# Own tokens and the C chunks first, and the y products of two groups in turn

**Profile.** One profiled execution on the slowest core, in us unless ns is written; L12 is line 12 of the kernel. 1 busy time (PEld: TensorE's weight loads), 2 busy tenths in 40 slices (PEclk: granted clock), 3 DMA queues, 4 the chain that ended last, 5 costly groups with the idle time before them and its releaser, 6 DMA issues.

```text
span 987.8 us, 10642 instructions; the slowest of 8 cores (6.8 to 987.8 us)
## 1 busy us (share of the span) xinstructions
PE 867.0 (88%) x4520; PEld 460.8 (47%) x4520; DVE 328.1 (33%) x524; ACT 233.3 (24%) x332; POOL 46.4 (5%) x97
## 2 busy tenths in 40 slices
PE   3898997999999999999889998969877777778876
PEld 1555665666666666666556653423222222332222
DVE  2345743736746466464465532010000000000001
ACT  2344422534434355342233320001000000000000
POOL 1000000000000000000000000000000000000000
PEclk9999999999999999999899998999999999998999
DMA  8999897688797888888687799999999999999995
GB/s 362 427 425 419 301 342 271 261 317 328 291 349 286 320 333 311 311 305 305 218 321 276 284 361 431 428 426 425 431 425 429 428 427 429 427 429 427 428 429 218
DMA packets 25183, 354.57 MB, mean 359 GB/s; under 512 B 2800, under 2 KB 2800, under 8 KB 3504
## 3 DMA queue, kind: packets, MB, share of 16 engines
q1 hardware_dynamic: 13392, 186.38, 46.4%
q0 software_dynamic: 11744, 167.52, 42.4%
HBM read 353.36 MB, written 0.52 MB: 358 GB/s over the span
## 4 chain that ended last, share of the span: by engine, by line
PE 56%; DMA 37%; DVE 4%; issue 1%; ACT 1%; SPq 0%; DVEq 0%
DMA ring_sb<-weights 37%; PE wide_ps L589 26%; PE tall_ps L626 14%; PE tall_ps L628 7%; PE tall_ps L646 2%; PE turn_ps L548 1%; PE y_ps L726 1%; DVE w_lo_sb L1086 1%; ACT w_hi_sb L803 1%; PE turn_ps L701 1%; PE tall_ps L673 1%; PE tall_ps L675 0%; PE tall_ps L674 0%; PE y_ps L626 0%; PE turn_ps L758 0%
## 5 line engine op out<-in xcount | busy, mean ns | idle before, releaser
L626 PE MATMUL tall_ps<-x_hl_sb,w_hi_sb 128*128 128x512 f32 x640 | 236.7, 411 | 15.4 <-DVE w_lo_sb L1086 15.4
L589 PE MATMUL wide_ps<-ring_sb,x_t_sb 128*64 128x512 f32 (+1 forms) x768 | 162.7, 569 | 43.9 <-DMA ring_sb<-weights 42.4
L1086 DVE TENSOR_TENSOR w_lo_sb<-ring_sb,w_hi_sb 128x1024 fp32r<-128x1024 f32 (+1 forms) x98 | 117.3, 1214 | 196.4 <-ACT w_hi_sb L803 196.0
L628 PE MATMUL tall_ps<-x_hl_sb,w_lo_sb 128*128 128x256 f32 x640 | 182.1, 285 | 0.0
L589 PE MATMUL wide_ps<-ring_sb,x_own_sb 128*64 128x512 f32 x640 | 148.0, 604 | 18.4 <-DMA ring_sb<-weights 18.4
L626 PEld LDWEIGHTS tall_ps<-x_hl_sb,w_hi_sb 128*128 128x128 f32 x640 | 123.1, 192 | 76.2 <-issue 46.7
L803 ACT ACTIVATE w_hi_sb<-ring_sb 128x1024 fp32r<-128x1024 f32 (+1 forms) x98 | 100.6, 1046 | 135.3 <-PE tall_ps L628 60.9
L628 PEld LDWEIGHTS tall_ps<-x_hl_sb,w_lo_sb 128*128 128x128 f32 x640 | 123.6, 193 | 0.0
L589 PEld LDWEIGHTS wide_ps<-ring_sb,x_t_sb 128*64 128x64 f32 x768 | 52.0, 138 | 150.9 <-DMA ring_sb<-weights 73.7
L589 PE MATMUL wide_ps<-ring_sb,hidden_t_sb 128*64 128x512 f32 (+2 forms) x368 | 83.6, 603 | 19.0 <-DMA ring_sb<-weights 18.8
L589 PEld LDWEIGHTS wide_ps<-ring_sb,x_own_sb 128*64 128x64 f32 x640 | 42.8, 138 | 98.8 <-issue 92.3
(11 more groups left out here) (165 smaller groups left out, 555.9 us busy)
## 6 DMA issues: line engine op xcount, KB each, us to landing
ring_sb<-weights SPq DMA_DIRECT2D x85, 2048.0 KB, 18.9
ring_sb<-weights POOLq DMA_DIRECT2D x79, 2048.0 KB, 16.4
x_raw_sb<-x_win SPq DMA_DIRECT2D x1, 2048.0 KB, 8.0
ln_par_sb<-ln_rows SPq DMA_DIRECT2D x1, 2048.0 KB, 17.7
ring_sb<-weights SPq DMA_DIRECT2D x1, 1600.0 KB, 24.3
ring_sb<-weights SPq DMA_DIRECT2D x1, 1024.0 KB, 19.4
ring_sb<-weights POOLq DMA_DIRECT2D x1, 1024.0 KB, 17.8
ring_sb<-weights POOLq DMA_DIRECT2D x1, 512.0 KB, 14.3
```

Source lines behind the costliest of these rows:

```text
L589: mm = pe.matmul(wide(w)[OWN * j:OWN * j + OWN, first:first + n], stationary(w, PER * k + i), weights[:, at:at + n], start=k == 0 and i == ...
L626: pe.matmul(bank, hi[:, cols], x.rearrange("p o t -> p (o t)"), start=m == 0 and k == 0, stop=False, skip_group_check=True)
L628: mm = pe.matmul(bank[:, 0:SEQ], lo[:, cols], x[:, 0, :], start=False, stop=m == 1 and k == KT // 2 - 1, skip_group_check=True)
L1086: V.tensor_tensor(lo_of(chunk_of[chunk])[:, cols], weights[:, cols], w_hi[:, m, 0:n].bitcast(F32), ALU.subtract).then_inc(lo_done, 1)
```

**Starting point.**

- time, median of 3 runs: 990.82 us (990.61 to 995.1)
- profiled execution: 989.49 us, span 987.8 us
- PE / PEld busy: 867.0 us (88%) / 460.8 us
- DVE / ACT busy: 328.1 us / 233.3 us
- DMA: 354.57 MB, mean 359 GB/s
- chain that ended last: PE 56%, DMA 37%, DVE 4%
- of it by line: loads of the ring 37%, L589 26%, L626 14%, L628 7%, L646 2%, L726 1%

**Reference program.**

```python
proj = x @ w_in
z, xbc, dt, q, k, v, ga, gb = jnp.split(proj, IN_SPLITS, axis=-1)
xbc = jax.nn.silu(causal_depthwise_conv(xbc, conv_w, conv_b))   # 4 taps
xs, bm, cm = jnp.split(xbc, (4096, 4096 + 1024), axis=-1)       # 8 groups x 128 of B and of C
y = ssd_chunked(xh, dt, a, bm, cm) + d_skip[:, None] * xh       # 64 heads of 64, 8 groups of 8
y_ssd = rms_norm_by_group(y * silu(z)) * ssd_norm_w
y_att = sliding_window_sink_attention(q, k, v, sinks)
merged = sigmoid(ga) * (y_ssd @ w_pa) + sigmoid(gb) * (y_att @ w_pb)
x = layer_norm(alpha * x + merged @ w_o)
x = layer_norm(alpha * x + swiglu(x))
```

**Change tried.** The list of steps now begins with the eight C chunks and their convolutions, the split of the token window in the middle of them; the six wide chunks that stood first are spread over the eight groups. The own tokens have a load of their own, ahead of all others; the first load of weights is a single chunk, the constants come behind it, and the token window behind the third load. The results for C are kept for all groups, and dt has a tile of its own. The y products of both groups of a pair are issued together, alternating between the two halves of the partitions.

```diff
@@ -76,8 +76,7 @@
 REACH = CONV_TAPS - 1
 PARTS = SSD_GROUPS // QUADS
 PART_K = 2 * KT // PARTS
-FIRST_LIGHTS = 6
-LIGHTS = [13, 13, 13, 13, 12, 12, 11, 11]
+LIGHTS = [14, 14, 14, 13, 13, 12, 12, 12]
 
 
 W_Q, W_Z, W_GA, W_GB, W_PB, W_PA, W_O, W_GU = 0, 2, 6, 8, 10, 12, 14, 16
@@ -139,8 +138,11 @@
             add("wide", w, k, chunk=True)
         at[0] += n
 
-    lights(FIRST_LIGHTS)
-    add("x_split")
+    for g in range(SSD_GROUPS):
+        add("tall", g, 1, chunk=True)
+        add("convolve", g, 1)
+        if g == SSD_GROUPS // 2 - 1:
+            add("x_split")
     add("dt_split")
     add("dt", chunk=True)
     add("kv_split", 0)
@@ -166,8 +168,8 @@
         extra[g, 3].append(("scores_cb", (g,), 1))
         for f in range(4):
             extra[(g, f + 3) if f < 3 else (g + 1, 0)].append(("x_turn", (g, f), 1))
-        extra[g + 1, 2 if g < SSD_GROUPS - 1 else 1].append(("y", (g,), 0))
     for p in range(PARTS):
+        extra[2 * p + 2, 1].append(("y", (p,), 0))
         last = p == PARTS - 1
         extra[2 * p + 2, 1 if last else 3].append(("y_norm", (p,), 0))
         extra[2 * p + 2, 2 if last else 5].append(("y_turn", (p,), 1))
@@ -181,12 +183,13 @@
 
     for g in range(SSD_GROUPS):
         for f in range(FEATS):
-            add("tall", g, f, chunk=True)
-
             following = {0: (g, 2), 1: None, FEATS - 1: (g + 1, 0)}.get(f, (g, f + 1))
+            if f != 1:
+                add("tall", g, f, chunk=True)
             if f and following and following[0] < SSD_GROUPS:
                 add("tall_split", *following)
-            add("convolve", g, f)
+            if f != 1:
+                add("convolve", g, f)
             for kind, details, turns in extra[g, f]:
                 add(kind, *details, turns=turns)
             if f == 0:
@@ -250,7 +253,7 @@
 
     cols = [chunk_cols(kind, details) for kind, c, t, details in chunk_steps]
     total = len(cols)
-    lone = set(range(total - len(LAST_COLS) - 1, total))
+    lone = {0} | set(range(total - len(LAST_COLS) - 1, total))
     loads, held, chunk, at, begin = [], [], 0, 0, 0
     while chunk < total:
         ring, most = RING, LOAD
@@ -340,11 +343,12 @@
         own_terms = sbuf("own_terms", GROUP_HEADS, OWN)
         skip_diag = sbuf("skip_diag", GROUP_HEADS, OWN)
         cb = sbuf("cb", 2, OWN)
+        dt_proj = sbuf("dt_proj", SEQ)
         low = sbuf("low", 2, SEQ)
         proj = sbuf("proj", SEQ)
         conv = sbuf("conv", 2, SEQ)
         b_act = sbuf("b_act", 2, SEQ)
-        c_act = sbuf("c_act", 2, OWN)
+        c_act = sbuf("c_act", SSD_GROUPS, OWN)
         x_act = sbuf("x_act", 2, SEQ)
         z_place = list(place)
         z_act = sbuf("z_act", PARTS, TILE)
@@ -470,6 +474,8 @@
             elif index:
                 wait_chunk(eng, split_chunks[index - 1][1])
 
+        conv_index = {details: n for n, details in enumerate(s[3] for s in steps if s[0] == "convolve")}
+
         def hidden_round(r):
             return sum(HIDDEN_ROUNDS[:r]), HIDDEN_ROUNDS[r]
 
@@ -486,13 +492,16 @@
 
         @block.sync
         def _(sp_eng):
-            sp_eng.dma_start(pack[:], a["pack"]).then_inc(consts_landed, 16)
-            sp_eng.dma_start(x_raw[:].rearrange("p n k t -> p (n k t)"), a["x_win"]).then_inc(x_landed, 16)
+            sp_eng.dma_start(x_own[:].rearrange("p k t -> p (k t)"), a["x_own"]).then_inc(x_own_ready, 16)
             mixer_done = chunk_of["tall", SSD_GROUPS - 1, FEATS - 1]
             params = places[chunk_of["wide", W_PA, 3 * PART_K // PER]][0]
             for n in range(len(loads)):
                 if not by_pool(n):
                     begin_load(sp_eng, n)
+                if n == 0:
+                    sp_eng.dma_start(pack[:], a["pack"]).then_inc(consts_landed, 16)
+                if n == 2:
+                    sp_eng.dma_start(x_raw[:].rearrange("p n k t -> p (n k t)"), a["x_win"]).then_inc(x_landed, 16)
                 if n == params:
 
                     wait_chunk(sp_eng, mixer_done)
@@ -559,8 +568,6 @@
 
             def wide_chunk(c, w, k):
                 last = k == WIDE_CHUNKS[w] - 1
-                if w == W_Q and k == 0:
-                    pe.wait_ge(x_own_ready, 1)
                 if k == 0 and w >= 2 and w not in (W_O, W_O + 1, W_DOWN, W_DOWN + 1):
                     wait_wide_taken(pe, w - 2)
                 if w == W_PB and k == 0:
@@ -632,10 +639,12 @@
                 mm.then_inc(chunk_used, 1)
 
             def tall_chunk(c, g, f):
-                n = FEATS * g + f
-                if n < 2:
-                    pe.wait_ge(kv_taken, n + 1)
-                else:
+                n = conv_index[g, f]
+                if n == 0:
+                    pe.wait_ge(x_own_ready, 16)
+                elif n in (SSD_GROUPS, SSD_GROUPS + 1):
+                    pe.wait_ge(kv_taken, n - SSD_GROUPS + 1)
+                elif n > 1:
                     pe.wait_ge(proj_taken, n - 1)
                 bank = tall_ps[:, n % 2, :]
                 if f == 1:
@@ -660,10 +669,12 @@
                     pe.wait_ge(consts_made, 3)
                     begin_turn(t)
                     for m in range(2):
-                        mm = pe.transpose(turn(t)[:, SSD_HEADS * m:SSD_HEADS * (m + 1)], proj[0:SSD_HEADS, P * m:P * (m + 1)],
+                        mm = pe.transpose(turn(t)[:, SSD_HEADS * m:SSD_HEADS * (m + 1)], dt_proj[0:SSD_HEADS, P * m:P * (m + 1)],
                                           ident[0:SSD_HEADS, 0:SSD_HEADS])
                     mm.then_inc(turn_done, 1)
                 elif kind == "kv":
+                    if details[0] == 0:
+                        pe.wait_ge(proj_taken, SSD_GROUPS)
                     for m in range(2):
                         k = 2 * details[0] + m
                         hi, lo = split_half(m, "kv", *details)
@@ -702,29 +713,30 @@
                               start=True, stop=True).then_inc(turn_done, 1)
                 elif kind == "scores_cb":
                     g = details[0]
-                    pe.wait_ge(conv_act, FEATS * g + 2)
+                    pe.wait_ge(conv_act, conv_index[g, 0] + 1)
                     begin_turn(t)
                     for m in range(2):
-                        mm = pe.matmul(turn(t)[:, OWN * m:OWN * m + OWN], b_act[:, g % 2, P * m:P * m + P], c_act[:, g % 2, :],
+                        mm = pe.matmul(turn(t)[:, OWN * m:OWN * m + OWN], b_act[:, g % 2, P * m:P * m + P], c_act[:, g, :],
                                        start=True, stop=True)
                     mm.then_inc(turn_done, 1)
                 elif kind == "x_turn":
                     g, f = details
-                    pe.wait_ge(conv_act, FEATS * g + f + 3)
+                    pe.wait_ge(conv_act, conv_index[g, f + 2] + 1)
                     turn_tiles(t, [x_act[:, f % 2, P * m:P * m + P] for m in range(2)])
                 elif kind == "y":
-                    g = details[0]
-                    pe.wait_ge(mix_ready, g + 1)
-                    for f in range(4):
-                        wait_turn_taken(pe, turn_of["x_turn", g, f])
-                    if g and g % QUADS == 0:
-                        pe.wait_ge(y_taken, g // QUADS)
-                    q = OWN * (g % QUADS)
+                    part = details[0]
+                    pe.wait_ge(mix_ready, QUADS * (part + 1))
+                    for j in range(QUADS):
+                        for f in range(4):
+                            wait_turn_taken(pe, turn_of["x_turn", QUADS * part + j, f])
+                    if part:
+                        pe.wait_ge(y_taken, part)
                     for h in range(GROUP_HEADS):
                         cols = slice(HEAD_DIM * h, HEAD_DIM * h + HEAD_DIM)
                         for m in range(2):
-                            mm = pe.matmul(y_ps[q:q + OWN, cols], mix[:, g % 2, m, h, :], x_tm[:, g % 2, m, cols],
-                                           start=m == 0, stop=m == 1)
+                            for j in range(QUADS):
+                                mm = pe.matmul(y_ps[OWN * j:OWN * j + OWN, cols], mix[:, j, m, h, :], x_tm[:, j, m, cols],
+                                               start=m == 0, stop=m == 1)
                     mm.then_inc(y_done, 1)
                 elif kind == "y_turn":
                     pe.wait_ge(y_normed, details[0] + 1)
@@ -822,11 +834,11 @@
                     if f == 0:
                         dst = b_act[:, g % 2, :]
                     elif f == 1:
-                        dst = c_act[:, g % 2, :]
+                        dst = c_act[:, g, :]
                     else:
                         dst = x_act[:, f % 2, :]
-                    if f < 2 and g >= 2:
-                        act.wait_ge(y_done, g - 1)
+                    if f == 0 and g >= 2:
+                        wait_turn(act, turn_of["scores_cb", g - 2])
                     if f >= 2 and (g, f) >= (0, 4):
                         gg, ff = (g, f - 4) if f >= 4 else (g - 1, f)
```

(16 more changed lines are left out.)

**Estimate beforehand.** TensorE was taken to bound the kernel between about 80 and 590 us, the DMA later. Middle 25 us shorter and start 8 us longer made 17 us less: 974 us, 8 in 10 between 962 and 984.

**After the run.** Run time went up by 1.9%.

The changed kernel takes 1011.25 us (median of 4 runs, 1007.07 to 1016.6) against 991.65 us for the kernel before on the same occasions: 1.0194 times as long, 95% interval 1.0139 to 1.0249. It is slower; 974 us was forecast.

The account below looks back on a forecast made before the run.

Parts of the forecast that it names:

- C chunks at 3.72 us each at the start: Start of the kernel: TensorE begins near 9 us and the eight C chunks end near 39 us.
- The dt chunk at 44 us, then 5 us back because loads are ahead: Start: dt begins 13 us later; about 5 return as k and v chunks no longer wait for loads; 8 us longer.
- C chunks out of the middle (29.8 us), six wide ones in (11 us): Middle: removing eight C chunks saves 29.8 us of TensorE work, six wide chunks from the start add 11 us.
- y products, 6 us: Middle: y products, 16.6 us in all, issued in turn into two column groups, take half to three quarters; 6 us off.
- The DMA-bound rest moves with the middle: After the middle: every us of TensorE work taken out there shifts the whole DMA-bound rest forward as much.
- The strongest way to the other side: Slower case: late loads for splits, 3 us in each of eight groups, start 8 us worse, 999 us; slower had chance 0.04.

**Why the prediction was wrong.**

The forecast was 17 us less: 25 off the middle (the tall chunks with the wide ones between them), 8 more at the start. The middle was right in sum and the start was wrong by 34 us: the first tall product came 42.5 us later instead of 8. Of these 34, 23 are dt beginning later than forecast, 2 dt itself, 4 the k and v chunks with what follows them, and 5 a gain that did not come.

- **C chunks at 3.72 us each at the start: the step that failed.** It was taken from a C chunk among wide and tall products in the middle. In a row at the start the eight took 54.9 us instead of 29.8, a record every 214 ns instead of 116, since TensorE stayed at 1.2 GHz (the granted clock read 0.50 at this spacing, when products of no use had been put ahead of the C chunks). This is the main cause of the measured outcome: with products of no use put ahead of and between the C products, so that the higher level is held there, the C stretch ended 14.6 us earlier and the mean span of the four cores fell from 997.6 to 983.9 us, against 978.7 before the change. The additions made a chunk 1.2 us longer (4.9 instead of 3.72 us), 9 us in eight, so the clock itself costs about 23 us, more than the 18.9 lost, as the rest of the change gains a little; this is an estimate. With the C chunks alone put back into their groups the kernel took 981.8 us, 1.4% less than the kernel before the change on the same occasion. The Trainium skill, TensorE: Matmul & The Clock Gate, section "What's actually happening", says that the engine idles at 1.2 GHz and is let up to 2.4 once it has been busy for a little; the first part agrees with the kernel before, whose first four wide chunks took 8.50 us, where two take 3.65 later; the other part doesn't hold here: TensorE was busy without a gap for 54.85 us and stayed at the lower level. Where they differ, the measurement decides.
- **The dt chunk at 44 us, then 5 us back because loads are ahead.** dt began at 67. The wait ahead of it was 3.4 us instead of 5, but the dt products themselves were half at the lower level, 8 us instead of 5.8. And there was nothing to get back: the k and v chunks took 38.2 us before the change, on the mean of the cores, and no run got below 37.6. After the change they took 41.8. Being ahead is bounded by the ring: the DMA was nearly idle (0.16 and 0.04 of its time in the windows of 50 to 60 and 64 to 75 us), most likely because all ten chunks were loaded and TensorE had freed none. On core 2 a load issued at 75.2 us landed at 93.6, and TensorE stood idle for 4.95 us for the split of its weights.
- **C chunks out of the middle (29.8 us), six wide ones in (11 us).** Right in sum: the tall stretch is 24.2 us shorter. Some of that is luck, as the y products gave 2.4 us more than forecast and waits for splits took some 5 more. They hide one loss that was not foreseen. With no C chunk between a group's first two tall ones, TensorE waits in the first group for the split of the second, because the 21 small operations on the step sizes stand ahead of it on VectorE:

```profile
141.94 0.77 PE L633 MATMUL tall_ps<-x_hl_sb,w_hi_sb 128*128 128x512 f32 x1 [5.53 <-DVE w_lo_sb L1095]
```

  The wait was 4.7 to 5.5 us on each of the four cores, once. That the missing C chunk is what uncovers it is argued, not tested.
- **y products, 6 us.** Right in kind, a little small: 64 records of two groups take 1.86 to 2.09 us, where two groups took 4.02; four times, 8.4 us. 64 records in two column groups take as long as 32 in one.
- **The DMA-bound rest moves with the middle.** Right: 408.6 us after the last tall product, 409.2 before.
- **The strongest way to the other side** was named as loads too late for the splits, 24 us in eight groups and 8 at the start, 999 us. Added to the 974 of the forecast these terms give 1006, so the figure was too low by its own sum. The time was as bad as that, but for another reason; waits for splits in the tall stretch were 9.0 to 13.8 us a core against 3.0 to 15.4 before, 11.5 against 6.7 on the mean.

Had the clock been held at no cost, the change would have come out close to the kernel before, some 4 us below it in the mean span by the same estimate, not 17: the start would still be some 20 us longer with dt behind eight C chunks, and with the additions in place half of the cores lost 9 to 12 us more among the k and v chunks than the other half. There one load took 36.4 us to land, with the DMA at its limit and 20 us after it stood idle. The kernel before has such loads too (30.0 us for one issued at 70.6 us on core 4), so the full ring need not be their cause; it was not isolated and stays open.

**What to carry to other kernels.**

The cost of an instruction read in one place is a cost among the neighbours it had there. Here products of 67 columns, cheap between products of 512, took 1.84 times as long in a row at the start, because TensorE was at its lower clock there and they didn't raise it. Before moving such work to the start, where the engine is at the lower level anyway, look at what will raise the clock, and put products with many columns ahead of it and between. And work moved to the front of a streaming kernel to fill idle time must be paced at least as fast as the loads: with a ring of fixed size, slower work turns into idle DMA, which comes back as waits later.

**What the runs showed of the hardware.**

- 128x67 products in float32 with a new 128x128 weight load each ran one record every 214 ns at 1.2 GHz, and at 2.4 GHz one every 116. In a row they never raised the level (54.85 us without a gap on each of the four cores; 47.86 us for seven chunks after the level had fallen). Once at the higher level they stayed there for two chunks in a row, 7.36 us; in another run the level fell behind one chunk and a wait of 1.2 to 2.2 us, so whether they hold it for long is open.
- With a wide chunk of four 512-column products behind each C chunk the level rose inside the first wide one on three cores, and only at about 30 us, behind the second, on the fourth. On two of the three it had fallen again in a wide chunk behind a wait of 1.7 us (3.50 and 3.31 us instead of 1.94).
- A bf16 product of 512 columns behind every second C product held the level through the C chunks where it had been raised before, and raised it after 3 to 18 us where it hadn't.
- A wait of some 3.5 us ahead of dt was followed by dt products at the lower level even where the C chunks had run at the higher (a pair every 0.64 us instead of 0.34).
- The granted clock of a window read 1.00 at the start of the changed kernel's trace at a spacing of 214 ns; in another run of the same products at the same spacing it read 0.50. The spacing of like instructions was the surer measure here.
